# Rotary half swap: a permutation matmul into PSUM in place of a VectorE stream shuffle

**Trace summary.** The page is one execution under the profiler, slowest core; times in us unless marked ns, Lnnn a source line. Parts: engine busy times, 40 slices in busy tenths (PEclk is TensorE's granted clock), DMA queues, the critical chain, the costliest instruction groups (busy, mean ns, idle before and its releaser), DMA issues.

```text
span 3790.8 us, 44190 instructions
## 1 busy us (share of the span) xinstructions
PE 3531.3 (93%) x16402; PEld 2845.0 (75%) x16402; DVE 1740.2 (46%) x2391; ACT 1439.5 (38%) x1852; POOL 1268.3 (33%) x278
## 2 busy tenths in 40 slices
PE   7999999999899999999779998999897899989997
PEld 5788778877688788878558776787685677768885
DVE  5624342336524643347851344434578613344445
ACT  3644232223734232233643334333335343343333
POOL 3233434433233434433112232444241122324432
PEclk9999999999999999999899999999999999999999
DMA  3121222221122222222111121222221111212221
GB/s 134 56 75 71 92 86 100 89 107 73 56 78 89 89 89 98 94 87 89 45 45 66 58 81 66 89 100 89 78 79 56 45 56 56 78 67 100 89 100 55
DMA packets 43809, 298.47 MB, mean 79 GB/s; under 512 B 4816, under 2 KB 5456, under 8 KB 8592
## 3 DMA queue, kind: packets, MB, share of 16 engines
q1 hardware_dynamic: 41696, 291.52, 20.8%
q10 hardware_dynamic: 1968, 4.94, 0.4%
HBM read 294.34 MB, written 2.10 MB: 78 GB/s over the span
## 4 chain that ended last, share of the span: by engine, by line
issue 72%; POOL 15%; PE 10%; DVE 1%; ACT 1%; POOLq 0%; DVEq 0%; ACTq 0%
POOL w_lo L306 15%; PE ps L404 3%; PE ps L406 3%; PE ps L405 3%; PE ps L486 0%; ACT x L1376 0%; DVE arena L1585 0%; ACT arena L1074 0%; POOLq L303 0%; DVE x L1620 0%; DVE arena L1608 0%; DVE tmp L1413 0%; ACT y_hi L1093 0%; DVE x L1827 0%; ACT x_hi L908 0%
## 5 line engine op out<-in xcount | busy, mean ns | idle before, releaser
L306 POOL TENSOR_TENSOR w_lo<-w_raw,w_hi 128x2048 fp32r<-128x2048 f32 x274 | 1268.1, 4629 | 2481.6 <-ACT w_hi L899 2481.6
L404 PE MATMUL ps<-x_hi,w_hi 128*128 128x512 f32 x2752 | 1103.6, 401 | 41.2 <-DVE x_lo L1398 25.9
L405 PE MATMUL ps<-x_lo,w_hi 128*128 128x512 f32 x2752 | 1084.8, 394 | 0.0
L406 PE MATMUL ps<-x_hi,w_lo 128*128 128x512 f32 x2752 | 1084.1, 394 | 0.0
L899 ACT ACTIVATE w_hi<-w_raw 128x2048 fp32r<-128x2048 f32 x274 | 522.2, 1906 | 507.8 <-PE ps L406 507.8
L404 PEld LDWEIGHTS ps<-x_hi,w_hi 128*128 128x128 f32 x2752 | 526.5, 191 | 162.9 <-DVE x_lo L1398 23.6
L406 PEld LDWEIGHTS ps<-x_hi,w_lo 128*128 128x128 f32 x2752 | 524.9, 191 | 112.6
L405 PEld LDWEIGHTS ps<-x_lo,w_hi 128*128 128x128 f32 x2752 | 526.1, 191 | 109.0 <-issue 2.9
L404 PE MATMUL ps<-y_hi,w_hi 128*128 128x512 f32 x1248 | 493.0, 395 | 25.2 <-DVE x L1620 13.0
L405 PE MATMUL ps<-y_lo,w_hi 128*128 128x512 f32 x1248 | 489.6, 392 | 0.0
L406 PE MATMUL ps<-y_hi,w_lo 128*128 128x512 f32 x1248 | 489.0, 392 | 0.0
(11 more groups left out here) (181 smaller groups left out, 3370.4 us busy)
## 6 DMA issues: line engine op xcount, KB each, us to landing
w_raw<-stream SPq DMA_DIRECT2D x274, 1024.0 KB, 4.8
x<-x_t SPq DMA_DIRECT2D x4, 512.0 KB, 5.6
rotary<-rot ACTq DMA_DIRECT2D x4, 512.0 KB, 3.6
y_t<-x SPq DMA_DIRECT2D x8, 256.0 KB, 2.1
ct<-consts ACTq DMA_DIRECT2D x2, 770.0 KB, 4.3
arena<-pos ACTq DMA_DIRECT2D x2, 256.0 KB, 2.4
vec<-vectors ACTq DMA_DIRECT2D x4, 116.0 KB, 2.0
ct<-consts ACTq DMA_DIRECT2D x1, 128.0 KB, 3.4
```

The lines of the kernel that those rows point to most:

```text
L306: nc.gpsimd.tensor_tensor(WL[:, s, :], RAW[:, s, :], WH[:, s, :].bitcast(F32), ALU.subtract)\
L404: pe.matmul(ps, wh, xh, start=(k == 0), stop=False)
L405: pe.matmul(ps, wh, xl, start=False, stop=False)
L406: return pe.matmul(ps, wl, xh, start=False, stop=last)
```

**Timings so far.**

| what | value |
|---|---|
| median of 3 runs | 3792.24 us (3790.86 to 3792.64) |
| the profiled execution: own time, span | 3792.64 us, 3790.8 us |
| TensorE matmul (PE) busy | 3531.3 us (93%) |
| TensorE weight load (PEld) busy | 2845.0 us (75%) |
| VectorE (DVE) busy | 1740.2 us (46%) |
| ScalarE (ACT) busy | 1439.5 us (38%) |
| GpSimd (POOL) busy | 1268.3 us (33%) |
| mean granted TensorE clock | 0.969 of full |

**Reference program.**

```python
def rope_half(x, pos):            # block 1, queries and keys of the window attention (head size 64)
    half = x.shape[-1] // 2
    ...
    x1, x2 = xf[..., :half], xf[..., half:]
    return jnp.concatenate([x1 * cos - x2 * sin, x2 * cos + x1 * sin], axis=-1).astype(x.dtype)

def rotate_every_two(x):          # block 1, queries and keys of the retention (head size 128)
    x1, x2 = x[..., ::2], x[..., 1::2]
    return jnp.stack([-x2, x1], axis=-1).reshape(x.shape)

def retention_rotation(x, pos):
    ...
    return (xf * cos + rotate_every_two(xf) * sin).astype(x.dtype)

def partial_rope(x, pos):         # block 2, queries and keys of the attention and of its indexer
    dh = x.shape[-1]
    rd = dh // ROPE_FRACTION_DIV  # the first 16 of 64
    half = rd // 2
    ...
    x1, x2 = xr[..., :half], xr[..., half:]
    rot = jnp.concatenate([x1 * cos - x2 * sin, x2 * cos + x1 * sin], axis=-1)
    return jnp.concatenate([rot.astype(x.dtype), x[..., rd:]], axis=-1)
```

**Change tried.** The shuffle on VectorE goes. In its place TensorE multiplies the tile by a 128 x 128 permutation matrix (fp32) into a PSUM bank, and VectorE's first multiplication reads that bank. The other three operations of a rotation stay. The matrices come with the constants; the order of features within a head, which the shuffle needed in block 1, is put back to the natural one. 52 such matmuls are added, 13 in each layer, each with waits of its own for ScalarE's copy and for the bank.

```diff
+            def swapped(src, perm, bank, after, name):
+                T.after(*after, own=False)
+                T.done(pe.matmul(PS[:, bank, :], perm, src, start=True, stop=True), *name)
...
-            def rope(x, swap, name, after, part=TMP[:, 2, :]):
+            def rope(x, ps, name, after, part=TMP[:, 2, :]):
                 V.after(*after)
-                V.done(dve.stream_shuffle(part, x, swap))
-                V.after()
-                V.done(dve.tensor_tensor(part, part, ROT[:, 1, :], ALU.mult))
+                V.done(dve.tensor_tensor(part, ps, ROT[:, 1, :], ALU.mult))
                 V.after()
                 V.done(dve.tensor_tensor(x, x, ROT[:, 0, :], ALU.mult))
...
+                before = {4: ("roped", 0), 2: ("roped", 4), 3: ("roped", 1)}
+                def swap_a(j):
+                    swapped(AR[:, j, :], CT[:, 256:384], 4 + j % 2,
+                            [("read", t, l, "q", j), (t, l, "n1_scaled", KD - 1) if j < 2 else (t, l) + before[j]],
+                            (t, l, "swap", j))
                 gemm_first(w["q"], KD, 2, XH, XL, h_ready, lambda m: (t, l, "q", m))
                 gemm(w["kv"], KD, 2, XH, XL, h_ready, lambda m: (t, l, "q", 4 + m))
                 T.after("consts_a", own=False)
+                swap_a(0)
+                swap_a(1)
                 gemm(w["q"] + 2, KD, 2, XH, XL, h_ready, lambda m: (t, l, "q", 2 + m))
+                swap_a(4)
...
                 for _ in retention_tiles(0):
                     pass
-                bank_reader[6] = (t, l, "v_read")
+                swap_a(2)
+                swap_a(3)
+                bank_reader[4], bank_reader[5], bank_reader[6] = (t, l, "roped", 2), (t, l, "roped", 3), (t, l, "v_read")
...
-                attention(pairs_a(l), l, t, fillers())
+                def retention_swaps():
+                    for j in range(8):
+                        swapped(AR[:, 6 + j, :], CT[:, 384:512], 3,
+                                [("read", t, l, "rqk", j), (t, l, "roped", 4 + j) if j else bank_reader[3]],
+                                (t, l, "swap", 5 + j))
+                        yield
+                attention(pairs_a(l), l, t, fillers(), retention_swaps())     # one step per pair, after outputs(i)
...
                 for i in range(7):
                     (gemm if i else gemm_first)(w["q"] + i, KD, 2, XH, XL, h_ready, lambda m: (t, l, "q", 2 * i + m))
+                    if i:
+                        swap_b(2 * i - 2)
+                        swap_b(2 * i - 1)
                 fillers = tok_pair(w["v"], "av", h_ready, t, l)
                 run(fillers)
+                swap_b(12)
```

More of the change, by code:

```diff
@@ L46 @@
 DN_ALPHA = (2.0 * DEPTH) ** 0.25
-ROPE_ORDER = np.r_[0:16, 32:48, 16:32, 48:64]
 NPA = 33 + 4 * FF1_GROUPS
@@ L72, in _stream @@
         q, k, v, rq, rk, rv, rg, ga, gb = np.split(w, [512, 640, 768, 1280, 1792, 2816, 3840, 4864], axis=1)
-        q = q.reshape(D, 2, 4, HD).transpose(0, 2, 1, 3)[..., ROPE_ORDER].reshape(D, 512)
-        k = k.reshape(D, 2, HD)[..., ROPE_ORDER].reshape(D, 128)
+        q = q.reshape(D, 2, 4, HD).transpose(0, 2, 1, 3).reshape(D, 512)
         wa = i["w_a"][l].reshape(2, 4, HD, D).transpose(1, 0, 2, 3).reshape(512, D)
@@ L138, in _vectors, with _swap @@
     return out
-CA = dict(ident=0, ones=128, decay=512, xi=1024, zeta=1536, mask=1540)
-CB = dict(ident=0, ones=128, later=384, total=512, inv=514)
+CA = dict(ident=0, ones=128, perm_a=256, perm_r=384, decay=512, xi=1024, zeta=1536, mask=1540)
+CB = dict(ident=0, ones=128, perm_b=256, later=384, total=512, inv=514)
 CW = 1796
+def _swap(pairs):
+    m = np.zeros((P, P), np.float32)
+    for to, of in pairs:
+        m[of, to] = 1.0
+    return m
 def _constants():
@@ L153, in _constants @@
     half = HD // 2
+    a[:, 256:384] = _swap([(r, (r // HD) * HD + (r % HD + half) % HD) for r in range(P)])
+    a[:, 384:512] = _swap([(r, r ^ 1) for r in range(P)])
     idx = np.arange(P)
@@ L164, in _constants @@
     a[:, 1668:1796] = np.where(idx[None, :] <= idx[:, None], 0.0, NEG)
+    b[:, 256:384] = _swap([(r, r // 64 * 64 + (r % 64 + 8) % 16) if r % 64 < 16 else (r, r) for r in range(P)])
     t = np.arange(P)
@@ L174, in _constants @@
     inv = np.power(f(10000.0), -np.arange(half, dtype=f) / f(half)).astype(f)
-    dim = np.tile(ROPE_ORDER, 2)
-    ang = (pos[None, :] * inv[dim % half][:, None]).astype(f).astype(np.float64)
-    sign = np.where(dim < half, -1.0, 1.0)[:, None]
+    ang = (pos[None, :] * inv[np.arange(P) % half][:, None]).astype(f).astype(np.float64)
+    sign = np.where(np.arange(P) % HD < half, -1.0, 1.0)[:, None]
     rot[0, :, 0], rot[0, :, 1] = np.cos(ang), np.sin(ang) * sign
@@ L183, in _constants @@
     return np.stack([a, b]), rot
-SWAP_A = [r ^ 16 for r in range(32)]
-SWAP_R = [r ^ 1 for r in range(32)]
-SWAP_B = [(r + 8) % 16 if r < 16 else r for r in range(32)]
 class Steps:
@@ L516, in inverse_deviation, with attention @@
                 keep_clock(bank, 2)
-            def attention(pairs, l, t, fillers):
+            def swapped(src, perm, bank, after, name):
+                T.after(*after, own=False)
+                T.done(pe.matmul(PS[:, bank, :], perm, src, start=True, stop=True), *name)
+            def attention(pairs, l, t, fillers, steps):
                 ring[0] = 2
@@ L554, in attention @@
                     outputs(i)
+                    run(steps)
                 for _ in fillers:
@@ L679, in fillers @@
                         yield from gemm_tiles(w["ga"] + p, KD, 2, XH, XL, h_ready, lambda m: (t, l, "ga", 2 * p + m))
-                attention(pairs_a(l), l, t, fillers())
+                def retention_swaps():
[5 more added lines that the diff above has]
+                attention(pairs_a(l), l, t, fillers(), retention_swaps())
+                bank_reader[3] = (t, l, "roped", 12)
                 for p in range(2):
@@ L750, in _, with swap_b @@
                 h_ready = lambda k: (t, l, "x_lo", k)
+                def swap_b(j):
+                    swapped(AR[:, j, :], CT[:, 256:384], 4 + j % 2,
+                            [("read", t, l, "q", j), (t, l, "rot_tables"), (t, l, "roped", j - 2) if j > 1 else bank_reader[4 + j]],
+                            (t, l, "swap", j))
                 for i in range(7):
                     (gemm if i else gemm_first)(w["q"] + i, KD, 2, XH, XL, h_ready, lambda m: (t, l, "q", 2 * i + m))
+                    if i:
+                        swap_b(2 * i - 2)
+                        swap_b(2 * i - 1)
                 fillers = tok_pair(w["v"], "av", h_ready, t, l)
                 run(fillers)
+                swap_b(12)
                 T.after(("read", t, l, "q", 13), bank_reader[6], own=False)
@@ L780, in fillers @@
                         yield from gemm_tiles(w["gq"] + p, KD, 2, XH, XL, h_ready, lambda m: (t, l, "gq", 2 * p + m))
-                attention(pairs_b(l), l, t, fillers())
+                attention(pairs_b(l), l, t, fillers(), iter(()))
                 for p in range(2):
@@ L1652, in _ @@
                 for j in (0, 1, 4, 2, 3):
-                    rope(AR[:, j, :], SWAP_A, (t, l, "roped", j), [("read", t, l, "q", j), ("rot", l, 0)])
+                    rope(AR[:, j, :], PS[:, 4 + j % 2, :], (t, l, "roped", j), [(t, l, "swap", j), ("rot", l, 0)])
                 def retention_ropes():
                     for j in range(8):
-                        rope(AR[:, 6 + j, :], SWAP_R, (t, l, "roped", 5 + j), [("read", t, l, "rqk", j), ("rot", l, 1)],
+                        rope(AR[:, 6 + j, :], PS[:, 3, :], (t, l, "roped", 5 + j), [(t, l, "swap", 5 + j), ("rot", l, 1)],
                              YSCR[:, KD + 7, :])
@@ L1710, in _ @@
                 for j in range(13):
-                    rope(AR[:, j, :], SWAP_B, (t, l, "roped", j), [("read", t, l, "q", j), (t, l, "rot_tables")])
+                    rope(AR[:, j, :], PS[:, 4 + j % 2, :], (t, l, "roped", j), [(t, l, "swap", j)])
                 iw = ST[:, 32:64].rearrange("p (n h) -> p n h", n=NB)
```

**Effect.** The edit cost 0.86% of the run time.

The kernel after takes 3826.0 us (median of four runs) against 3792.0 us beside it: the ratio is 1.0086, with a 95% interval of 1.0075 to 1.0098, so about 33 us more. It is slower, as forecast, but by less than the forecast range allowed (3832 to 3857 us).

What follows compares the result with a forecast made beforehand. The prediction took TensorE, busy 93% of the span, to bound the kernel. It added 45 us of swap matmuls and 6 us of extra idling to 3792 us, giving 3843 us, between 3832 and 3857.

Steps and rivals of the forecast that it cites:

- the sign: Whole kernel: predicted slower, with chances 0.94 slower, 0.03 same and 0.03 faster.
- TensorE's time for the swaps between projection tiles: Added fp32 matmuls, 0.87 us each, 52 making 45 us, nearly all on the path between tiles TensorE runs back to back.
- The cost of the late swaps: Block 1, before the first scores: two rotations delay the softmax, TensorE idles about 3 us more per layer, 6 us in all.
- the one on the attention pairs: Attention pairs: one 5.5 us TensorE tile covers the rotation, so little of VectorE's removed 38 us is on the path.
- The strongest rival: Swaps fall into TensorE's idle time (about 260 us), VectorE's freed 38 us shortens softmax chains: near 3765 us; chance of faster 0.03.

**Why the forecast had the sign right and the size wrong.**

**The main cause of the slowdown, TensorE's time for the swaps between projection tiles, was forecast rightly.** A swap, the fp32 permutation matmul of 128x128 by 128x512 that replaces a shuffle, was put at 0.87 us of TensorE. Between projection tiles each one moved everything behind it by 0.88 us, and TensorE had no idle time before any of them. The 26 in block 2 moved the end of their stretches by 11.4 us in each layer, 22.8 us in all; with block 2 alone changed the kernel took 1.0051 times as long as before (1.0037 to 1.0065, 14 to 25 us). That is the larger part of the 33 us.

**The cost of the late swaps was right in its sum, not in its parts.** In block 1 the swaps of the third and fourth query stand right before the first pair of heads, so the first softmax waits for two rotations. 6 us beyond the swaps themselves were forecast, 3 us in each of the two layers. The first five rotations and the first pair took 14.0 us more, of which ten swaps at 0.87 us are 8.7, which leaves 5.3 us. With those swaps one tile earlier the profiled execution was 5.7 us shorter than that of the changed kernel. But up to the second pair's transposes 4.1 us of this were won in the second layer and 0.5 us in the first, where ScalarE waits for a transfer before the first exponentials anyway (2.25 us in the kernel before). That the sum came out is in part luck.

**The step that failed is the one on the attention pairs.** It said that one 5.5 us tile on TensorE covers the rotation there, so that VectorE's freed time buys nothing and the 16 swaps of the retention's tiles cost their full 14 us. In the trace of the kernel before, four of the eight rotations in each layer have GpSimd's split of a weight panel running beside them, and one of the rotation's operations then takes about 5 us in place of 0.69. Such a rotation lasts 7.2 us. In three of the four the softmax behind it ends later than TensorE's tile, and TensorE stands idle, for 2.85 us in five of these six waits and 2.21 us in one. Behind the five it runs its next matmuls at the lower clock, 0.42 to 0.43 us apart in place of 0.23, and takes 8.9 to 9.7 us to the next pair's transposes, against 7.6 us behind the sixth. In those pairs VectorE, held up by GpSimd, sets the pace (no run moved GpSimd's pass, so that it holds VectorE up is read from the traces), so a matmul more on TensorE is free and a shuffle less on VectorE is worth more there than its length. Alone, 16 more matmuls in these places changed nothing (ratio 0.9998, 0.9989 to 1.0007); alone, the 16 shuffles left out gave 13 to 14 us (0.9963, 0.9949 to 0.9976); the retention's part of the change by itself made the kernel 7 to 8 us faster (0.9980, 0.9971 to 0.9989). So these 16 rotations were 8 us of gain and not 14 us of loss, which is 22 us off the sum: 3843 less 22 is 3821 us, and with 2 us that arose behind the last swap, in code that the change leaves alone and from a cause that stays open, 3823 us against the 3826 us measured. The strongest rival that the forecast named, swaps in TensorE's idle time and softmax chains made shorter by VectorE's 38 us, is what happened in these pairs, though not elsewhere; the 3765 us put on it do not follow from its terms, as 3792 less 38 is 3754 us.

**Where the profile said so beforehand.** The median of the shuffle, 0.736 us, and the usual 0.69 us of the multiplications hid the tail. The multiplication by the second table had a maximum of 4.98 us against a median of 0.69, and the wait of the transposes for the normalised softmax was the longest of TensorE's waits, 86.1 us in 37 pieces:

```profile
L1407 DVE TENSOR_TENSOR arena<-arena,rotary x52: 691/692/4975, 40.3 to 2818.0; 128x512 f32<-128x512 f32 x52
```

```profile
PEld ps L536 <- DVE tmp L1494: 86.1, 37, 5.0
```

Those two lines together suggest that VectorE is late in some pairs. The forecast read the wait of the first pair alone.

In the kernel after, the multiplication that reads PSUM and one table took at most 0.694 us in 52 executions, one of them (at 125.62 us) inside GpSimd's pass from 125.29 to 129.88 us, while the next one, with two SBUF inputs, took 4.08 us there and up to 4.20 us elsewhere. The Trainium skill, "SBUF — State Buffer", section "Who interferes with whom", says that "A DVE instruction with two SBUF inputs contends with a GpSimd instruction that reads SBUF", and that one with at most one SBUF input, outside the faster two-port modes, does not. The traces agree.

**What to carry to other kernels.**

An engine that is busy 93% of the time can still take work for nothing in the stretches where another engine sets the pace, and lose all of it elsewhere: price each place of an added instruction from its own stretch, and look at the maximum of the durations on the other engine's chain, not at the median alone. The same edit was worth about -8 us in the attention pairs and +37 us in its other places, so such a change is best made place by place. An operation that has to be ready for the next stage goes ahead of the last tile before that stage, not behind it.

**What the runs showed of the hardware that was not expected.**

With 0.87 us of matmuls added in each attention pair, the first 2.85 us gap of TensorE closed and the granted clock was 1.00 where it had been 0.86 over the same 12.4 us, so the added matmuls sped up the ones behind them. At two other gaps, which stayed 2.64 and 2.63 us long, they did not. Its length alone does not tell which gap the lower clock follows: in the kernel with the shuffles left out, the next pair ran at a clock of 1.00 behind a gap of 2.81 us and of 0.81 behind one of 2.71 us.

VectorE's stream shuffle took at most 0.756 us in all 52 executions, six of them wholly inside a pass of GpSimd (as at 41.90 us, in the pass from 41.20 to 46.21 us), while each of the multiplications and the addition behind it took up to 5 us in some.
